# Expert products as three float32r products of high and low halves

### What does this kernel compute?

```python
h = x + merged @ w_o
out = h + hier_moe(rmsnorm(h, norm2_w), ...)
# hier_moe: top-2 of 4 experts in the best of 4 groups, gate = p_g * top_p / sum(top_p)
h = silu(einsum('btd,edf->btef', x, w_gate)) * einsum('btd,edf->btef', x, w_up)
return einsum('btef,efd->btd', h * combine[..., None], w_down)     # d 1024, f 256
```

### What does the change do?

The expert products become three float32r products each (high by high, high by low, low by high), accumulated in PSUM. ScalarE places XT and hT in two copies (rounded and raw), and GpSimd takes the difference; the product of the Silu half and the up half moves to GpSimd, and ScalarE evacuates all of Y. Every expert's weights are split into a high and a low half, the low one in place of the raw: the first two experts by ScalarE and GpSimd in the route phase, the others by VectorE in the expert phase. There are three buffers and not four, and the first three experts are read in the output phase, whose h keeps two tiles and not nine. TensorE's step has the down products ahead of the turn, and turns tile j+2.

```diff
-BUFFERS = 4
+BUFFERS = 3
+EXPERT = KC * 512 + 2 * D
+AT_WH = WORDS - 2 * BUFFERS * EXPERT
+AT_WX = WORDS - BUFFERS * EXPERT
...
+        K["GUl"], K["Wdl"] = sb.at(AT_WX, "GU_lo", BUFFERS * KC, 512, dt=F32R), sb.at(AT_WX + BUFFERS * KC * 512, "Wd_lo", BUFFERS * 2, D, dt=F32R)
+        K["GUh"], K["Wdh"] = sb.at(AT_WH, "GU_hi", BUFFERS * KC, 512, dt=F32R), sb.at(AT_WH + BUFFERS * KC * 512, "Wd_hi", BUFFERS * 2, D, dt=F32R)
...
-        H = sb("h", NT, D)
-        x, hn, hs, w2, wr, hT, junk = sb("x", 2, D), sb("hn", 2, D), sb("hs", D), sb("w2", D), sb("wr", KC, P), sb("hT", KC, P), sb("junk", D)
+        x, hn, H, hs, w2, wr, hT, junk = sb("x", 2, D), sb("hn", 2, D), sb("h", 2, D), sb("hs", D), sb("w2", D), sb("wr", KC, P), sb("hT", KC, P), sb("junk", D)
...
+                if i % 2 and i // 2 < BUFFERS:
+                    load_expert(sp, A, K, i // 2, i // 2)
...
+                    if i >= 2:
+                        dve.wait_ge(scaled, i - 1)
+                        dve.wait_ge(h_out[i % 2], 16 * (i // 2))
...
-            for e in range(BUFFERS):
-                load_expert(sp, A, K, e, e)
...
+            def round_gates(e):
+                rows = slice(KC * e, KC * e + KC)
+                act.activation(K["GUh"][:, rows, :], K["GU"][:, rows, :], ACT.Copy).then_inc(w_rounded, 1)
...
+            act.wait_ge(K["w_in"][0], 48)
+            round_down(0)
...
+            round_gates(0)
+            act.wait_ge(K["w_in"][1], 48)
+            round_down(1)
+            round_gates(1)
+
+        @block.gpsimd
+        def _(pool):
+            for e in range(2):
+                for n, (low, raw, high, rows) in enumerate((("Wdl", "Wd", "Wdh", slice(2 * e, 2 * e + 2)), ("GUl", "GU", "GUh", slice(KC * e, KC * e + KC)))):
+                    pool.wait_ge(w_rounded, 2 * e + n + 1)
+                    pool.tensor_tensor(K[low][:, rows, :], K[raw][:, rows, :], K[high][:, rows, :].bitcast(F32), ALU.subtract)
...
             for e in range(BUFFERS, E):
-                say_ready(e - 2)
-
-
                 ends = sp.value_load(K["ends"][0:1, e - BUFFERS:e - BUFFERS + 1], min_val=0, max_val=SLOTS)
+                if e > BUFFERS + 1:
+                    sp.wait_ge(weights_ready, e - BUFFERS + 1)
                 sp.wait_ge(y_made, ends + 1)
                 load_expert(sp, A, K, e, e % BUFFERS)
-            for e in range(E - 2, E):
-                say_ready(e)
+
+        @block.vector
+        def _(dve):
+            for e in range(2, E):
+                b = e % BUFFERS
+                dve.wait_ge(K["w_in"][b], 48 * (e // BUFFERS + 1))
+                for low, raw, high, rows in (("GUl", "GU", "GUh", slice(KC * b, KC * b + KC // 2)), ("GUl", "GU", "GUh", slice(KC * b + KC // 2, KC * b + KC)),
+                                             ("Wdl", "Wd", "Wdh", slice(2 * b, 2 * b + 2))):
+                    dve.tensor_copy(K[high][:, rows, :], K[raw][:, rows, :])
+                    dve.drain()
+                    ins = dve.tensor_tensor(K[low][:, rows, :], K[raw][:, rows, :], K[high][:, rows, :].bitcast(F32), ALU.subtract)
+                ins.then_inc(weights_ready, 1)
...
+            def rest_of_rows(j, par):
+                pool.wait_ge(x_placed, j + 1)
+                high, low, raw = XT[par]
+                pool.tensor_tensor(low, raw, high.bitcast(F32), ALU.subtract).then_inc(x_split, 1)
+
+            def hidden(j, par):
+                pool.wait_ge(activated, j + 1)
+                pool.tensor_tensor(hg[par], hg[par], up[par], ALU.mult).then_inc(h_done, 1)
+
+            def rest_of_hidden(j, par):
+                pool.wait_ge(h_placed, j + 1)
+                high, low, raw = HT[par]
+                pool.tensor_tensor(low, raw, high.bitcast(F32), ALU.subtract).then_inc(h_split, 1)
...
+            def store(j):
+                pool.wait_ge(y_done, 2 * (j + 1))
                 if j:
...
+                    pool.wait_ge(y_out[1 - j % 2], 16 * ((j - 1) // 2 + 1))
+                add(j % 2, K["into"][:, j:j + 1])
+
+            def tile(j, ahead=True):
+                hidden(j, j % 2)
+                if ahead:
+                    pool.wait_ge(turned, j + 2)
+                    gather(j + 3, (j + 1) % 2)
+                rest_of_hidden(j, j % 2)
+                if j:
+                    store(j - 1)
+                rest_of_rows(j + 2, j % 2)
...
                 for n in range(2):
                     for k in range(2):
-                        mm = pe.matmul(psum[:, 5 + n, :], hT[par][:, k, :], K["Wd"][:, bass.ds(2 * b + k, 1), 512 * n:512 * n + 512], start=(k == 0), stop=(k == 1))
+                        rows, at = bass.ds(2 * b + k, 1), slice(512 * n, 512 * n + 512)
+                        pe.matmul(psum[:, 5 + n, :], high[:, k, :], K["Wdh"][:, rows, at], start=(k == 0), stop=False)
+                        pe.matmul(psum[:, 5 + n, :], high[:, k, :], K["Wdl"][:, rows, at], start=False, stop=False)
+                        mm = pe.matmul(psum[:, 5 + n, :], low[:, k, :], K["Wdh"][:, rows, at], start=False, stop=(k == 1))
                 mm.then_inc(y_made, 1)
...
-                pe.wait_ge(xt_done, j + 1)
+                pe.wait_ge(x_split, j + 1)
                 pe.wait_ge(weights_ready, e + 1)
                 for k in range(KC):
-                    mm = pe.matmul(psum[:, 2 + par, :], XT[par][:, k, :], K["GU"][:, bass.ds(KC * b + k, 1), :], start=(k == 0), stop=(k == KC - 1))
+                    rows = bass.ds(KC * b + k, 1)
+                    pe.matmul(psum[:, 2 + par, :], high[:, k, :], K["GUh"][:, rows, :], start=(k == 0), stop=False)
+                    pe.matmul(psum[:, 2 + par, :], high[:, k, :], K["GUl"][:, rows, :], start=False, stop=False)
+                    mm = pe.matmul(psum[:, 2 + par, :], low[:, k, :], K["GUh"][:, rows, :], start=False, stop=(k == KC - 1))
                 mm.then_inc(gu_done, 1)
-                if not end:
-                    turn(i + par, 1 - par)
                 if before is not None:
                     down(j - 1, 1 - par, first, before)
+                if not end:
+                    turn(i + 1, par)
                 turn_hidden(j, par)
...
+            def place(j, par, first=False):
+                high, _, raw = XT[par]
+                act.wait_ge(turned, j + 1)
+                if not first:
+                    act.wait_ge(gu_done, j - 1)
+                act.activation(high.rearrange("p a b -> p (a b)"), psum[:, 0:2, :].rearrange("p a b -> p (a b)"), ACT.Copy)
+                act.activation(raw.rearrange("p a b -> p (a b)"), psum[:, 0:2, :].rearrange("p a b -> p (a b)"), ACT.Copy).then_inc(x_placed, 1)
```

More of the change, by code:

```diff
@@ L208, in build @@
         phase_merge(nc, A, K, out, sb, psum)
-        sb.free((SMALL, AT_PAIR), (AT_PAIR + 6 * D, WORDS))
+        K["GU"], K["Wd"] = sb.at(AT_WX, "GU", BUFFERS * KC, 512), sb.at(AT_WX + BUFFERS * KC * 512, "Wd", BUFFERS * 2, D)
+        K["w_in"] = [sem(f"expert_w_in{b}") for b in range(BUFFERS)]
+        sb.free((SMALL, AT_PAIR), (AT_PAIR + 6 * D, AT_WX))
         phase_output(nc, A, K, out, sb, psum)
[L212 to L217, removed]
+        K["into"], K["share"], K["last_into"] = K["knorm"][:, 0:SLOTS].bitcast(I32), K["combine"][:, 0:SLOTS], K["combine"][:, SLOTS:SLOTS + 4].bitcast(I32)
+        K["GUl"], K["Wdl"] = sb.at(AT_WX, "GU_lo", BUFFERS * KC, 512, dt=F32R), sb.at(AT_WX + BUFFERS * KC * 512, "Wd_lo", BUFFERS * 2, D, dt=F32R)
+        K["GUh"], K["Wdh"] = sb.at(AT_WH, "GU_hi", BUFFERS * KC, 512, dt=F32R), sb.at(AT_WH + BUFFERS * KC * 512, "Wd_hi", BUFFERS * 2, D, dt=F32R)
+        sb.free((SMALL, AT_WH))
         phase_route(nc, A, K, sb, psum)
-        sb.free((SMALL, start))
+        sb.free((SMALL, AT_WH))
         phase_experts(nc, A, K, out, sb, psum)
@@ L1910, in phase_output @@
             sem(n) for n in ("h_made", "h_done", "ssq_done", "rstd_done", "scaled", "hn_done", "turned", "t_done", "routed", "r_done"))
-        hn_out, h_out = [sem("hn_out0"), sem("hn_out1")], sem("h_out")
+        hn_out, h_out = [sem("hn_out0"), sem("hn_out1")], [sem("h_out0"), sem("h_out1")]
         Wo, wl, ssq, rstd = K["Wo"], K["Wol"], sb("ssq", NT), sb("rstd", NT)
@@ L1941, in _ @@
                         load_merged(sp, K, i + 1)
-                    sp.dma_start(out["y_all"][cols(j), :], H[:ROWS[j], j, :]).then_inc(h_out, 16)
+                    sp.dma_start(out["y_all"][cols(j), :], H[:ROWS[j], j % 2, :]).then_inc(h_out[j % 2], 16)
                     sp.wait_ge(hn_done, j + 1)
                     sp.dma_start(K["hn_dram"][cols(j), :], hn[:ROWS[j], j % 2, :]).then_inc(hn_out[j % 2], 16)
+                if i % 2 and i // 2 < BUFFERS:
+                    load_expert(sp, A, K, i // 2, i // 2)
             j = NT - 1
             sp.wait_ge(h_done, j + 1)
-            sp.dma_start(out["y_all"][cols(j), :], H[:ROWS[j], j, :]).then_inc(h_out, 16)
+            sp.dma_start(out["y_all"][cols(j), :], H[:ROWS[j], j % 2, :]).then_inc(h_out[j % 2], 16)
             sp.wait_ge(hn_done, j + 1)
```

(163 more changed lines are left out.)

19 lines of the change are left out of this document (1 added, 18 removed).

### Where does the old version spend its time?

One profiled execution on the slowest core, in us unless ns is written; L12 is line 12 of the kernel. 1 busy time (PEld: TensorE's weight loads), 2 busy tenths in 40 slices (PEclk: granted clock), 3 DMA queues, 4 the chain that ended last, 5 costly groups with the idle time before them and its releaser, 6 DMA issues. The chain is left out here.

```text
span 1719.1 us, 26280 instructions
## 1 busy us (share of the span) xinstructions
PE 1485.2 (86%) x9351; PEld 1115.3 (65%) x9352; DVE 676.6 (39%) x1536; ACT 513.4 (30%) x1206; POOL 292.8 (17%) x509
## 2 busy tenths in 40 slices
PE   5999899976888888866777999999799459999996
PEld 3555555555878787764557999999577334444442
DVE  4544665574655555453313221212422332112211
ACT  2433343343655555542223111110322101011100
POOL 1000110112333333322320000000000001222121
PEclk8999999987899999987888999999899769999998
DMA  7002200031010201207945222112344566979863
GB/s 234 1 1 66 92 28 14 23 93 50 7 56 9 67 9 53 86 29 248 332 122 180 67 59 83 55 51 87 118 144 140 191 227 202 295 232 274 236 177 49
DMA packets 155618, 192.73 MB, mean 112 GB/s; under 512 B 13608, under 2 KB 125743, under 8 KB 155503
## 3 DMA queue, kind: packets, MB, share of 16 engines
q1 hardware_dynamic: 142894, 147.16, 26.4%
q0 software_dynamic: 12608, 44.05, 9.6%
HBM read 152.18 MB, written 39.79 MB: 112 GB/s over the span
## 5 line engine op out<-in xcount | busy, mean ns | idle before, releaser
L2409 PE MATMUL psum<-GU,XT 128*128 x416 | 185.6, 599 | 5.8 <-issue 4.2
L2409 PEld LDWEIGHTS psum<-GU,XT 128*128 128x128 f32 x416 | 77.7, 192 | 95.2 <-issue 94.8
L1804 PE MATMUL psum<-x_hi,Wg_hi 128*128 128x368 f32 x384 | 127.8, 333 | 9.2 <-DVE Wg_lo L1864 9.2
L1805 PE MATMUL psum<-x_lo,Wg_hi 128*128 128x368 f32 x384 | 127.9, 333 | 0.0
L1806 PE MATMUL psum<-x_hi,Wg_lo 128*128 128x368 f32 x384 | 127.3, 332 | 0.0
L536 PE MATMUL psum<-xT,Wr 128*128 128x368 f32 x384 | 124.4, 478 | 3.0 <-PEq L241 3.0
L541 PE MATMUL psum<-Wr,xT 128*128 128x512 f32 (+1 forms) x288 | 126.6, 592 | 0.0
L1061 PE MATMUL psum<-Wa_hi,x_hi 128*128 128x384 f32 (+1 forms) x288 | 105.3, 365 | 20.2 <-DVE Wa_lo L1309 9.8
L1888 DVE TENSOR_TENSOR g<-g,psum 128x368 f32<-128x368 f32 x48 | 23.6, 534 | 205.4 <-PE psum L1818 205.4
L536 PEld LDWEIGHTS psum<-xT,Wr 128*128 128x128 f32 x384 | 72.8, 193 | 48.2 <-issue 8.4
L1062 PE MATMUL psum<-Wa_lo,x_hi 128*128 128x384 f32 (+1 forms) x288 | 101.7, 353 | 0.0
(11 more groups left out here) (365 smaller groups left out, 3064.7 us busy)
## 6 DMA issues: line engine op xcount, KB each, us to landing
Kp<-cache_k SPq DMA_DIRECT2D x64, 256.0 KB, 5.0
Vp<-cache_v POOLq DMA_DIRECT2D x64, 256.0 KB, 4.9
GU<-w_gate SPq DMA_DIRECT2D x16, 1024.0 KB, 5.7
GU<-w_up SPq DMA_DIRECT2D x16, 1024.0 KB, 12.7
Wd<-w_down SPq DMA_DIRECT2D x16, 1024.0 KB, 13.7
Wr<-w_in SPq DMA_DIRECT2D x8, 1024.0 KB, 7.6
Wg<-w_in SPq DMA_DIRECT2D x16, 512.0 KB, 5.2
Wa<-w_in SPq DMA_DIRECT2D x12, 512.0 KB, 5.5
```

The lines of the kernel that those rows point to most:

```text
L1804: pe.matmul(banks[j], wh[:, k, half(j)], xh[:, k, chunk(n)], start=(k == 0), stop=False)
L1805: pe.matmul(banks[j], wh[:, k, half(j)], xl[:, k, chunk(n)], start=False, stop=False)
L2409: mm = pe.matmul(psum[:, 2 + par, :], XT[par][:, k, :], K["GU"][:, bass.ds(KC * b + k, 1), :], start=(k == 0), stop=(k == KC - 1))
```

### How long did it take before?

| what | value |
|---|---|
| time, median of 3 runs (lowest to highest) | 1722.9 us (1717.65 to 1727.18) |
| the profiled execution: time, span | 1720.72 us, 1719.1 us |
| TensorE busy, whole span | 1485.2 us (86%) |
| output phase / route phase / expert phase, about | 1203 to 1355 / 1355 to 1398 / 1398 to 1719 us |
| TensorE busy in 1440 to 1620 us, granted clock | 180.0 of 180 us, 1.00 |
| DMA share and rate in 1440 to 1500, 1500 to 1560, 1560 to 1620 us | 0.98 and 313, 0.83 and 238, 0.82 and 245 GB/s |
| TensorE's wait for the first gathered rows (ends 1398.4 us) | 11.6 us |
| VectorE copy of 128x1024 (L2477) | 1219 ns |
| GpSimd subtraction or product of 80x1152 (L718), of 128x256 (L1274) | 2247 ns, 734 ns |
| GpSimd issue of one gather, of one add to y_all | 979 ns, 1589 ns |

### Did it help?

Change in run time: +5.4%.

The changed kernel takes 1816.15 us (median of four runs, 1807.6 to 1821.71) against 1723.18 us before: a ratio of 1.0538, with a 95% interval of 1.048 to 1.0595. It is 93 us slower; the profiled executions' spans, 1820.1 and 1719.1 us, differ by 101 us. Three phases lost time.

| profiled execution | output phase ends | route phase | expert phase | span |
|---|---|---|---|---|
| before | 1354.7 us | 43.7 us | 320.7 us | 1719.1 us |
| after | 1380.4 us | 62.0 us | 377.7 us | 1820.1 us |
| difference | +25.7 | +18.3 | +57.0 | +101.0 |

A forecast was written before the change was run, and what follows sets the result against it. The prediction took TensorE to set the expert phase's pace. Savings of 29 us on tiles and 6 us at the start, less 8 us of split waits and 4 us of reads and chains, gave 23 us faster: 1700 us, range 1673 to 1730.

The forecast's parts named there:

- What the products save: Expert phase, TensorE: 36 float32r matmuls take 8.3 us, turns 1.4, so 9.7 us a tile, not 11.44; at most 45 us saved.
- The chain of adds would hold a tile at 10.3 us: Expert phase: adds to y_all, each waiting for the last, stretch a tile to 10.3 us, so 29 us is saved.
- Waits for split weights: "about 8 us in all": Expert phase: 14.3 us reading plus 12 us splitting, 26 us, against some 20 us of work; costs about 8 us.
- GpSimd's work "fits" in 6.5 us a tile: Expert phase: GpSimd's own work, some 6.5 us a tile, was claimed to fit, with no cost in the sum.
- Reads in the output phase and longer chains: "some 4 us": Reads joining the output phase and longer ScalarE and GpSimd chains at the end were to cost some 4 us.
- The gain at the start, 6 us: First rows no longer queue behind four experts' weights, for which TensorE waited 11.6 us: 6 us less.
- The strongest way to be slower that the prediction named: Expert phase: adds, gathers and GpSimd's subtractions pace a tile at 12 us or more, about 1745 us; chance of slower 0.15.

### Why was the prediction wrong?

The forecast was 1700 us, 23 us faster; it came out 93 us slower, at 1816 us. The main cause is the split of each expert's weights by VectorE in the expert phase. With that split left out and the products on raw weights the kernel took 1760.0 us, 56 us less, and its expert phase 314.5 and not 377.7 us. The whole account, in us of the profiled executions:

| step | us |
|---|---|
| expert phase: three float32r products for one, all else as before | -42.0 |
| expert phase: the rest of the change without the split (three buffers, turn behind the down products, rows and hidden split by ScalarE and GpSimd) | +35.8 |
| expert phase: VectorE splits, nobody waits for it | +25.4 |
| expert phase: TensorE waits for the split | +37.8 |
| output phase ends later: rows queue behind the first experts' weights (23.4), the phase begins later (2.3) | +25.7 |
| route phase: GpSimd's subtractions stop VectorE | +18.3 |
| sum | +101.0 |

The four expert terms are differences of that phase in runs built on one another, 320.7, 278.7, 314.5, 339.9, 377.7 us; in the runs with raw weights SyncE reads an expert only when the one before has landed (expert 4's read came 18.0 us after expert 3's, and 10.1 in the changed kernel). TensorE stood 12.5 us for landings without the split, so some us of the +35.8 may belong to that, and be lacking in the +37.8.

The traces show where in a tile the expert phase's time went. Cut each of 25 tiles in two, from its first gate product to the end of the product of the Silu half and the up half, and from there to the next tile's first gate product (sums in us):

| kernel | first turn to first gate product | first piece: to the product's end | second piece: to the next gate product | last tile's first gate product to the end | phase |
|---|---|---|---|---|---|
| before | 3.5 | 204.3 | 84.9 | 28.0 | 320.7 |
| products alone | 3.5 | 173.5 | 75.8 | 25.8 | 278.7 |
| the change without the split | 6.6 | 195.5 | 84.5 | 27.9 | 314.5 |
| split made, not awaited | 7.3 | 220.6 | 84.2 | 27.8 | 339.9 |
| the change | 7.3 | 226.3 | 116.6 | 27.4 | 377.7 |

The turn of the hidden rows waits for that product and stands ahead of the next tile's gate products in TensorE's queue. With the split made and not awaited the second piece was 2.5 and 3.3 us by turns over 16 tiles, as without the split, although the first varied from 7.5 to 10.5 us: the way through that product sets the pace. VectorE's presence costs 25.1 us in the first piece and nothing in the second: 10.8 us in GpSimd's product itself, 4.0 us in GpSimd coming to it late, and 10.1 us in gate products at the lower clock, 1.2 and not 2.4 GHz (up to 8.3 us a tile and not 5.7; 7.2 us, for one, after TensorE had stood 2.59 us). The wait for the split is in the second piece, +32.4 us, and the lower clock behind it in the first, +5.7 us.

- **What the products save.** The prediction said 45 us at most: 36 matmuls at 0.23 us a tile and not 12 products at 0.87 us. This was right: the products alone, in the kernel before, made it 39 us faster and the expert phase 42.0 us shorter.
- **The chain of adds would hold a tile at 10.3 us.** With the products alone tiles took 9.5 and 10.2 us by turns while one add landed in 8.9 us and the DMA engines were 0.94 to 1.06 busy. In the change without the split 16 tiles that waited for no weights took 10.36 us on the mean. So the number was met, but by luck: another chain, the one through the product of the Silu half and the up half, set it.
- **Waits for split weights: "about 8 us in all".** This step failed. The cycle was read about right, a read of 14 us and a split of some 12 (10.6 us undisturbed, 12 to 15 with GpSimd at work), but it was set against 20 us of work, the tiles of the two experts between. TensorE's queue puts the down products that free a buffer behind the next expert's first gate products, so with one tile each only one tile's work is left: 11.1 us at the first wait, against 28.7 us from the read to the split's end. A stalled expert also delays the read that comes after it. TensorE waited 49.2 us in six waits, and the granted clock, 1.00 from 1440 to 1620 us before, was 0.81 to 0.91 there.
- **GpSimd's work "fits" in 6.5 us a tile.** VectorE's effect on it was left out of the sum, and so was the fact that one of its products stands in the way from tile to tile. With the split made but not awaited, the kernel took 1786.2 us, 26 us more than without it: GpSimd's issue of a gather went from 990 to 2008 ns, its 128x256 product from 734 to 1152 ns.
- **Reads in the output phase and longer chains: "some 4 us".** The reads cost some 23 us alone: from its first product on the output phase took 162.0 us, 138.6 before, and 141.3 with the reads moved behind its last store. The merged rows are issued behind 3 MB of weights on one queue, some 5 us late, and then took 10.2 us from issue to use and not 6.5. The Trainium skill, page "DMA: Bandwidth & Descriptors", section "Queues, rings and completion order", says that descriptors on a DMA engine are consumed in the order of their ring; the trace agrees, with ScalarE's wait for those rows at 14.21 us where it had been 5.06. The longer chains were priced at the end alone; they lengthen every tile, as told below.
- **The route phase was not in the sum at all.** GpSimd's subtractions there held up VectorE's sort; with them gone the phase fell from 62.0 to 40.2 us.
- **The gain at the start, 6 us.** The wait for the first rows did fall, from 11.6 to 8.1 us, 3.5 us and not 6. It is swallowed by the terms above.

The strongest way to be slower that the prediction named, a tile paced by the adds, the gathers and GpSimd's subtractions under VectorE's splitting, had part of the mechanism (25 us, though through GpSimd's product of the Silu half and the up half), and missed the larger part, the wait for the split.

The 35.8 us that the change costs without the split, against the products alone, are 22.0 us in the first piece of the tiles, 8.7 in the second (with the waits for landings), 3.1 ahead of the first gate product and 2.1 after the last one's start. Of the 22.0 us, ScalarE's second operation on the gate and up halves takes 9.1, GpSimd's product in VectorE's place 6.4, and gate products at the lower clock 7.8; GpSimd comes to its product 1.2 us sooner than VectorE did. So the longer chain through ScalarE and GpSimd costs some 14 us. Which of the change's other parts make the rest was not tested apart.

### What carries over to other kernels?

A faster product has to be paid for with whatever prepares its operands: cost that work per buffer as read, then split, then use, and check which instruction frees the buffer and what stands ahead of it in its queue. Find the chain that leads from one tile to the next, and price every operation on it once a tile. Time the same engine pair together before putting elementwise work on VectorE and GpSimd at once. Reads that are moved into an earlier phase should not stand in a queue ahead of that phase's own rows, and at its end they stand ahead of the next phase's constants unless those are issued first.

### What did the hardware show?

In these traces VectorE and GpSimd held each other up for whole instructions. VectorE's scan over 128x16, with two operands in SBUF, took 8.53 us beside a GpSimd subtraction of 128x4096 and 0.19 us in the run without one; GpSimd's 128x256 product took 2.16 us once, beside a subtraction of VectorE's, in place of 0.74. The Trainium skill, page "SBUF — State Buffer", section "SBUF: two separate sides", calls this an exclusive lock on a port pair that is held for the full instruction, by VectorE when it reads two operands in SBUF (against a GpSimd operation that reads SBUF) or runs a two-port mode. The trace agrees, and in the one instance also with what this leaves out: VectorE's operation with one operand in PSUM took 0.39 us beside the same GpSimd work, and 0.41 us without it.
